# The four largest experts of a mixture-of-experts layer in several visits each, with small experts between them

**Profile.** How to read it: one execution, slowest core, us unless ns; L and a number is a source line. 1 busy time by engine, 2 the same in 40 slices (tenths; PEclk the granted TensorE clock), 3 DMA queues, 4 the chain that set the end, 5 groups by cost and what they waited for, 6 DMA issues and landing times.

```text
span 1670.1 us, 48785 instructions
## 1 busy us (share of the span) xinstructions
PE 1454.3 (87%) x19907; PEld 831.6 (50%) x19907; DVE 775.1 (46%) x1882; ACT 304.1 (18%) x844; POOL 531.6 (32%) x535
## 2 busy tenths in 40 slices
PE   2899998989969899998989899999897897897880
PEld 1456565565445455555555455555453454453440
DVE  3897475633554344344444343444342343342436
ACT  4231275532211111011111110111011010110100
POOL 3067998308012232222222222222221221221210
PEclk7999999979859999999999999999998998998995
DMA  9532224881827931949696989899999999999997
GB/s 260 182 51 51 82 58 112 290 233 69 333 94 300 417 150 58 416 180 369 266 402 263 413 361 415 360 373 416 415 415 416 415 416 416 415 416 415 417 407 280
DMA packets 108483, 493.23 MB, mean 295 GB/s; under 512 B 17776, under 2 KB 22176, under 8 KB 71808
## 3 DMA queue, kind: packets, MB, share of 16 engines
q1 hardware_dynamic: 98080, 468.55, 72.3%
q0 software_dynamic: 8416, 16.98, 2.8%
q10 hardware_dynamic: 1888, 6.30, 1.1%
HBM read 474.18 MB, written 17.84 MB: 295 GB/s over the span
## 4 chain that ended last, share of the span: by engine, by line
PE 52%; DMA 27%; SPq 10%; DVE 7%; ACT 2%; issue 2%; ACTq 0%; POOLq 0%; DVEq 0%
DMA w_ring<-mlp_w 22%; PE bank L1869 20%; PE bank L1851 11%; SPq L441 6%; PE bank L1549 3%; SPq L437 3%; PE bank L1718 3%; PE bank L1643 2%; DMA ada_half<-ada_w 2%; DMA x_all<-x 1%; PE bank L1887 1%; PE bank L1843 1%; DVE in_ops L969 1%; PE bank L1652 1%; PE bank L1831 1%
## 5 line engine op out<-in xcount | busy, mean ns | idle before, releaser
L1869 PE MATMUL bank<-w_ring,xs_T 128*32 128x256 f32 x10240 | 615.5, 393 | 51.7 <-DMA w_ring<-mlp_w 51.7
L1869 PEld LDWEIGHTS bank<-w_ring,xs_T 128*32 128x32 f32 x10240 | 333.7, 114 | 294.3 <-DMA w_ring<-mlp_w 75.0
L664 POOL DMA_INDIRECT xs<-h_rows,row_idx x82 | 189.0, 2305 | 748.5 <-DVE row_idx L1390 707.6
L1851 PE MATMUL bank<-w_ring,act_T 128*32 128x256 f32 x5120 | 325.4, 392 | 44.6 <-DMA w_ring<-mlp_w 44.5
L1851 PEld LDWEIGHTS bank<-w_ring,act_T 128*32 128x32 f32 x5120 | 151.6, 112 | 153.2 <-DMA w_ring<-mlp_w 47.3
L1411 DVE TENSOR_SCALAR glu<-bank 128x128 f32<-128x128 f32 x160 | 46.6, 291 | 378.9 <-PE bank L1869 378.9
L969 DVE TENSOR_TENSOR slot_onehot<-iota_slots,slots 128x2048 bf16<-128x2048 f32 x83 | 189.4, 2281 | 0.0
L944 ACT ACTIVATE sigmoid<-glu 128x128 f32<-128x128 f32 x160 | 49.0, 306 | 723.1 <-DVE glu L1411 723.1
L685 POOL DMA_INDIRECT ys_rows<-y_rows_sb,row_idx x80 | 82.0, 1025 | 145.8 <-DVE y_rows_sb L969 143.6
L1385 DVE TENSOR_REDUCE row_idx_f<-bank 128x1 f32<-128x3 f32 x82 | 13.2, 160 | 191.5 <-PE bank L1831 191.5
L948 ACT ACTIVATE act_T<-bank 128x128 f32<-128x128 f32 x160 | 44.3, 277 | 279.7 <-PE bank L1887 279.7
(11 more groups left out here) (352 smaller groups left out, 1564.8 us busy)
## 6 DMA issues: line engine op xcount, KB each, us to landing
w_ring<-mlp_w SPq DMA_DIRECT2D x384, 1024.0 KB, 22.4
ada_half<-ada_w SPq DMA_DIRECT2D x16, 1024.0 KB, 6.7
dense_ring<-w_in SPq DMA_DIRECT2D x4, 2048.0 KB, 9.6
dense_ring<-ada_w SPq DMA_DIRECT2D x3, 2048.0 KB, 31.3
final_rows<-ys_rows SPq DMA_DIRECT2D x4, 1024.0 KB, 18.0
final_rows<-ys_rows SPq DMA_DIRECT2D x2, 2048.0 KB, 13.9
ada_slab<-ada_w SPq DMA_DIRECT2D x1, 2048.0 KB, 41.3
state_ir<-state_ri SPq DMA_DIRECT2D x4, 512.0 KB, 5.3
```

Of the source, the lines that this page charges most:

```text
L664: pool.indirect_dma_start(out=xs[:], out_offset=None, in_=h2_v, in_offset=bass.IndirectOffsetOnAxis(ap=idx[:, 0:1], axis=0), bounds_check= ...
L1851: last = mm(bk[BLK * j:BLK * j + BLK, 0:ZW], x(h0 + i), w[:, i, ZW * j:ZW * j + ZW], start=False, stop=(stop and i == 1))
L1869: last = mm(bank[q][BLK * j:BLK * j + BLK, 0:ZW], x_part(k), wring[n % SLOTS][:, q, ZW * j:ZW * j + ZW], start=False, stop=(k == KT - 1))
```

**Old kernel.**

- median of 3 runs: 1681.12 us (1677.32 to 1681.61)
- profiled execution, its own time: 1672.17 us
- its span: 1670.1 us
- TensorE matmul busy: 1454.3 us (87%)
- VectorE busy: 775.1 us (46%)
- GpSimd busy: 531.6 us (32%)
- chain that ended last, TensorE: 52%
- chain that ended last, DMA: 27%, of which the weight slots 22%
- HBM traffic over the span: 295 GB/s mean
- blocks of 32 rows (scatters of results): 80

**Task.**

```python
def expert_ffn(xb, w1, b1, w2, b2):
    z = xb @ w1 + b1
    x_glu = jnp.minimum(z[..., ::2], SWIGLU_LIMIT)
    x_lin = jnp.clip(z[..., 1::2], -SWIGLU_LIMIT, SWIGLU_LIMIT)
    act = x_glu * jax.nn.sigmoid(SWIGLU_ALPHA * x_glu) * (x_lin + 1.0)
    return act @ w2 + b2

def moe(h, router_w, router_b, mlp1_w, mlp1_b, mlp2_w, mlp2_b):
    ...
    logits = (ht @ router_w + router_b).astype(jnp.float32)
    top_vals, top_idx = lax.top_k(logits, TOP_K)
    gates = jax.nn.softmax(top_vals, axis=-1)
    ...
x = x + g2 * moe(h2, ...)      # x: (1, 512, 1024), w1: (1024, 2048), w2: (1024, 1024), fp32, 32 experts
```

**Modification.**

- Rank 0 (most tokens) is worked off in 4 visits, ranks 1 to 3 in 3 visits each; block number j of an expert in m visits belongs to visit j mod m. Between two visits of a large expert comes one visit of a small one. After that the remaining experts alternate, small and large, and the smallest is last.
- The weights of a large expert stay in their 12 slots from its first visit to its last. Slots are given out from a table worked out when the program is built: chunk n takes the slot of the chunk that the (n - 24)th last use frees.
- There are 24 slots; the last consists of two halves in different places, loaded by two transfers. Space for it comes from smaller tables: the one-hot comparison is 128x512 and not 128x2048 (one column for each of 32 rows, spread to 128 rows by one more small matmul in each block), the sigmoid goes to PSUM, and one of the gate buffers is single.
- The routing stage before the loop makes a start for each visit, in more operations on VectorE and GpSimd.
- In a block, the 16 row-number matmuls and the transposes of the gathered rows change places on TensorE, and ScalarE copies the gathered rows out after the second half of the activation.

```diff
-MAXB = S * TOPK // BLK + E
...
-SLOTS = len(SLOTS_KIB)
+SPLIT_KIB = (128, 188)
+SLOTS = len(SLOTS_KIB) + 1
 UNUSED = 4096.0
-assert all((E * CPE - 1 - i) % SLOTS not in (16, 17) for i in range(CPE))
+SPLIT = (4, 3, 3, 3)
+PMAX = max(SPLIT)
+NEVER = 64.0
+
+
+def visit_order():
+
+    small = list(range(len(SPLIT), E - FIXED))[::-1]
+    final = small.pop(0)
+    order = [E - 1]
+    for big, parts in enumerate(SPLIT):
+        for i in range(parts):
+            if i or big == 0:
+                order.append(small.pop(0))
+            order.append(big)
+    while small:
+        order.append(small.pop(0))
+        if small:
+            order.append(small.pop())
+    return order + [final]
+
+
+ORDER = visit_order()
+V = len(ORDER)
+MAXB = S * TOPK // BLK + V
+RANKS = list(dict.fromkeys(ORDER))
+POS = [RANKS.index(r) for r in ORDER]
+PART_VISITS = [[v for v in range(V) if POS[v] == q] for q in range(E)]
+FREED = [(POS[v], c) for v in range(V) if PART_VISITS[POS[v]][-1] == v for c in range(CPE)]
+
+
+def chunk_slots():
+
+    slot, turn, loads = [], [], [0] * SLOTS
+    for n in range(E * CPE):
+        if n >= SLOTS:
+            q, c = FREED[n - SLOTS]
+            assert PART_VISITS[q][-1] < PART_VISITS[n // CPE][0]
+        slot.append(n if n < SLOTS else slot[CPE * q + c])
+        loads[slot[n]] += 1
+        turn.append(loads[slot[n]])
+    return slot, turn
+
+
+SLOT, TURN = chunk_slots()
+assert all(SLOT[E * CPE - 1 - i] not in (16, 17) for i in range(CPE))
...
+        wsplit = [at(f"w_split{i}", k, [P, 1024]) for i, k in enumerate(SPLIT_KIB)]
...
+        ohs = at("slot_onehot", K0 + 1.625, [P, NT * TOPK, BLK], BF16)
...
+        def w_half(slot, i):
+
+            return wsplit[i][:] if slot == SLOTS - 1 else wring[slot][:, i, :]
...
-                    sp.dma_start(wring[n % SLOTS][:].rearrange("p i n -> p (i n)"),
-                                 I["mlp1_w"][0, e, P * c:P * c + P, :].rearrange("o p n -> p (o n)")).then_inc(w_loaded[n % SLOTS], 16)
+                    src = I["mlp1_w"][0, e, P * c:P * c + P, :].rearrange("o p (i n) -> p (o i) n", i=2)
                 else:
-                    src = I["mlp2_w"][0, e, 256 * (c - W1P):256 * (c - W1P) + 256, :]
-                    sp.dma_start(wring[n % SLOTS][:], src.rearrange("o (i p) n -> p (o i) n", p=P)).then_inc(w_loaded[n % SLOTS], 16)
+                    src = I["mlp2_w"][0, e, 256 * (c - W1P):256 * (c - W1P) + 256, :].rearrange("o (i p) n -> p (o i) n", p=P)
+                if slot < SLOTS - 1:
+                    sp.dma_start(wring[slot][:], src).then_inc(w_loaded[slot], 16)
+                else:
+                    for i in range(2):
+                        sp.dma_start(wsplit[i][:], src[:, i, :]).then_inc(w_loaded[slot], 16)
...
-                e, c = (n - SLOTS) // CPE, (n - SLOTS) % CPE
-                if c == 0 or n == SLOTS:
-                    last_block = sp.value_load(nbi[0:1, E + e:E + e + 1], min_val=0, max_val=MAXB - 1)
+                q, c = FREED[n - SLOTS]
+                if c == 0:
+                    v = V + PART_VISITS[q][-1]
+                    last_block = sp.value_load(nbi[0:1, v:v + 1], min_val=0, max_val=MAXB - 1)
                 if n % CPE == 0:
                     expert = sp.value_load(eat[0:1, n // CPE:n // CPE + 1], min_val=0, max_val=E - 1)
                 sp.wait_ge(s["w_used"], last_block * CPE + (c + 1))
                 chunk(n, expert)
...
-                act.activation(sg[:, q, :], glu[:, q, :], ACT.Sigmoid, scale=1.702).then_inc(s["g_sg"], 1)
+                act.activation(bank[7][:, 0:GW], glu[:], ACT.Sigmoid, scale=1.702).then_inc(s["g_sg"], 1)
...
+                act_out(1, b * 2)
                 x_out(b + 2)
-                act_out(1, b * 2)
...
-            ch(dve.tensor_scalar(cmpt[:], thr[0:E, :], COL(5), None, ALU.is_lt))
-            ch(dve.tensor_reduce(COL(6), cmpt[:], AX.X, ALU.add))
-            ch(dve.tensor_scalar(COL(7), COL(6), 1.0, None, ALU.max))
-            dve.tensor_copy(nbB[:], COL(7).to_broadcast([E, P])).then_inc(s["route_in"], 1)
+            ch(dve.tensor_scalar(cmpt[:], thrm[:], COL(5), None, ALU.is_lt))
+            ch(dve.tensor_reduce(partn[:, 1, :], cmpt[:], AX.X, ALU.add))
+            ch(dve.scalar_tensor_tensor(partn[:, 2, :], partn[:, 1, :], 1.0, partn[:, 0, :], ALU.max, ALU.mult))
+            dve.tensor_copy(nbB[:], bc(partn[:, 2, :], 2, P, [E, PMAX, P])).then_inc(s["route_in"], 1)
 
             dve.wait_ge(s["part_mm"], 5)
-            ch(dve.tensor_copy(COL(8), bank[0][0:E, E:E + 1]))
-            dve.tensor_scalar(endB[:], COL(7).to_broadcast([E, P]), COL(8), None, ALU.add).then_inc(s["route_in"], 1)
-            ch(dve.tensor_copy(rt[:, 0, :], bank[0][:, 0:E]))
-            ch(dve.scalar_tensor_tensor(slotE[:], bc(rt[:, 0, :], 1, NT, [P, NT, E]), float(BLK),
-                                        bank[7][:, 0:NT * E].rearrange("p (t e) -> p t e", e=E), ALU.mult, ALU.add))
+            dve.tensor_copy(cvB[:], bank[2][0:V, P:2 * P]).then_inc(s["route_in"], 1)
+            ch(dve.tensor_copy(DF[:].rearrange("p a e -> p (a e)"), bank[0][:, 0:(2 * PMAX - 1) * E]))
+            ch.free(tt(dstep[:], DF[:, 1:PMAX], DF[:, 0:PMAX - 1], ALU.subtract))
+            ranks = bank[7][:, 0:NT * E].rearrange("p (t e) -> p t e", e=E)
+            for i in range(PMAX - 1):
+                ch.free(dve.scalar_tensor_tensor(later[:, i], bc(DF[:, PMAX + i], 1, NT, [P, NT, E]), float(BLK), ranks, ALU.mult, ALU.is_le))
+            ch.sync()
+            ch(tt(later[:], later[:], bc(dstep[:], 2, NT, [P, PMAX - 1, NT, E]), ALU.mult))
+            ch(dve.tensor_reduce(slotE[:], later[:].rearrange("p i t e -> p t e i"), AX.X, ALU.add))
+            ch(tt(slotE[:], slotE[:], bc(DF[:, 0], 1, NT, [P, NT, E]), ALU.add))
+            ch(dve.scalar_tensor_tensor(slotE[:], slotE[:], float(BLK), ranks, ALU.mult, ALU.add))
...
-                tt(ohs[:], bc(iotab[:], 1, NT * TOPK, [P, NT * TOPK, P]), bc(dslot[:], 2, P, [P, NT * TOPK, P]),
+                tt(ohs[:], bc(iotab[:], 1, NT * TOPK, [P, NT * TOPK, BLK]), bc(dslot[:], 2, BLK, [P, NT * TOPK, BLK]),
...
-                dve.wait_ge(s["idx_mm"], v)
-                dve.tensor_reduce(idf[:, 0:1], bank[6][:, 0:3], AX.X, ALU.add).then_inc(s["idx_sum"], 1)
-                dve.tensor_reduce(idf[:, 1:2], bank[6][:, 0:4], AX.X, ALU.add).then_inc(s["idx_sum"], 1)
+                dve.wait_ge(s["idx_mm"], v * 2 - 1)
+                dve.tensor_copy(rsel[:], bc(bank[6][0:4, 0:BLK], 1, TILES, [4, TILES, BLK])).then_inc(s["idx_sum"], 1)
+                dve.wait_ge(s["idx_mm"], v * 2)
+                dve.tensor_copy(idf[:], bank[6][:, P:P + 2]).then_inc(s["idx_sum"], 1)
...
-                    last = mm(bank[6][:, 0:4], ohs[:, q, :], tokid[:, q, :], start=(q == 0), stop=(q == NT * TOPK - 1))
+                    last = mm(bank[6][0:4, 0:BLK], tokid[:, q, :], ohs[:, q, :], start=(q == 0), stop=(q == NT * TOPK - 1))
                 last.then_inc(s["idx_mm"], 1)
+
+            def row_columns(v):
+                pe.wait_ge(s["idx_sum"], v * 2 - 1)
+                mm(bank[6][:, P:P + 2], rsel[:].rearrange("p j r -> p (j r)"), pick[:], start=True, stop=True).then_inc(s["idx_mm"], 1)
...
-                w = wring[n % SLOTS]
-                pe.wait_ge(w_loaded[n % SLOTS], 16 * (n // SLOTS + 1))
+                pe.wait_ge(w_loaded[SLOT[n]], (32 if SLOT[n] == SLOTS - 1 else 16) * TURN[n])
                 for i in range(2):
                     for j in range(TILES):
-                        last = mm(bk[BLK * j:BLK * j + BLK, 0:ZW], x(h0 + i), w[:, i, ZW * j:ZW * j + ZW], start=False, stop=(stop and i == 1))
+                        last = mm(bk[BLK * j:BLK * j + BLK, 0:ZW], x(h0 + i), w_half(SLOT[n], i)[:, ZW * j:ZW * j + ZW], start=False, stop=(stop and i == 1))
...
-            for e in range(E):
-                if e == FIXED:
+            for v, e in enumerate(POS):
...
+                end = pe.value_load(nbi[0:1, v:v + 1], min_val=v + 1, max_val=MAXB)
                 with pe.Fori(start, end) as b:
                     pe.wait_ge(s["x_ev"], b + 1)
                     up(e)
                     act_turn(0, b)
-                    x_turn(b + 2)
+                    rows(b + 3)
                     pe.wait_ge(s["y2_ev"], b + 1)
                     biased(bank[2], e, 2048)
                     down(0, b, e)
                     act_turn(1, b)
-                    rows(b + 3)
+                    row_columns(b + 3)
+                    x_turn(b + 2)
                     down(1, b, e)
                 start = end
...
```

More of the change, by code:

```diff
@@ L206, in program, with pack @@
         n2w = at("norm2_w", C + 28, [P, D])
[L207 to L213, removed]
+        packed = [C + 32, K0 + 0.5625]
+        def pack(name, shape, dt=F32, kept=0):
+            t = at(name, packed[kept], shape, dt)
+            packed[kept] += -(-int(np.prod(shape[1:])) * (2 if dt == BF16 else 4) // 32) / 32
+            assert packed[0] <= 132 and packed[1] <= K0 + 1.625
```

(143 more changed lines are left out.)

33 lines of the change are left out of this document (13 added, 20 removed).

**Predicted.** The prediction took TensorE and the weight transfers to limit the expert phase in turns. From 1681 us, minus 65 us for earlier loading, plus 5 us for longer routing, it summed to 1621 us and predicted 1620 us, range 1595 to 1648 us.

**Outcome.** Change in run time: -5.4%.

The changed kernel takes 1584.79 us (median of 10 runs, 1570.81 to 1594.83) against 1675.81 us for the kernel before in the same 10 rounds; the ratio is 0.9461, 95% interval 0.9414 to 0.9508. It is 91 us faster, faster than forecast, and outside the range given.

A forecast was written before the change was run, and what follows sets the result against it.

The forecast's parts named there:

- The mechanism: Expert phase: loading moves into the early stretch where transfers stood still, running at about 80% there; gain about 65 us.
- the size of the loss: Expert phase, 575 to 1634 us: 1059 us less 968 us for 79 blocks leaves about 91 us lost to weights.
- The forecast gain: Whole kernel: about 65 us gained in the expert phase, against some 5 us for longer routing; 1681 to 1621 us.
- The second failed step: TensorE's two products in the expert phase: idled 51.7 and 44.5 us for weights, set beside the 91 us loss.
- the block: Expert loop on TensorE: 16 row matmuls stay, one more behind them; the block's 12.26 us stays within 0.2 us.
- Stalls of 20 to 30 us: Later expert phase, 17 experts: 515 to 535 us of transfers against about 540 us of TensorE, 20 to 30 us stalls left.
- The routing: Before the expert loop, on the path: longer routing adds some 5 us.
- The one-hot comparison: VectorE, off the path: falls from 2.28 us to about a quarter, but VectorE isn't the limit.
- The strongest way to a slower kernel: Expert loop: too little lookahead room, row matmuls lengthen blocks by over 1 us; about 1700 us; slower given 0.05.

**Why the time fell further than predicted.**

**The cause of the result.** TensorE lost 157 us to weight loading in the expert phase of the kernel before and loses 40 us after the change; that is 117 us regained. Against it stand 21 us from longer blocks (80 blocks at 12.53 us, not 12.26 us) and about 4 us from the longer routing: 117 - 21 - 4 = 92 us, and 91 us were measured (1675.8 to 1584.8 us). The main cause is the interleaving: with the small experts taken from between the visits of the large ones, and all else of the change kept, the kernel took 1657.6 us, 73 us more (69 us by the ratios to the kernel before). The 24th slot is worth 27 us: with the interleaving undone, 23 slots in place of 24 took 1684.3 us. All the rest of the change, the smaller tables and the lighter work in a block included, gained nothing: that last kernel is about 8 us slower than the kernel before.

**The mechanism was right.** The prediction said that transfers stop early, while a large expert with many blocks holds its slots, and that TensorE then waits late, while experts have few blocks; visits in turn would let DMA load a small expert during each part of a large one. It took DMA for 80% busy in the early part; at 600 to 650 us it is 91%, and over the whole phase it rose from 88% to 97%, with the same work of about 1000 us. SyncE's longest wait for a slot fell from 82.5 to 23.1 us, short enough for the chunks already issued to keep DMA busy. That DMA and TensorE would then be nearly balanced is so: after the change the phase takes 1039 us, DMA needs about 1000 us of it and TensorE alone 999 us.

**The step that failed: the size of the loss.** The prediction let the expert phase begin at about 575 us with 79 blocks to come, and so took 91 us for lost. The first product starts at 490.7 us, and the phase has 80 blocks. The entries near 575 us in the chain of waits were only the first block behind a long transfer on that chain, not the first block of all; six blocks lay ahead of it, and the 79 were counted as if they all came after it, where 74 did. Without any reloads the kernel before needs 977 us for its phase and took 1134 us, a loss of 157 us. A count of matmuls by 50 us windows, or the first start of the product's row, would have shown it. The forecast gain was 60 us and 91 us were measured; the miss would have been larger had two errors not gone the other way: the longer blocks, at nothing in the sum, cost 21 us, and 40 us of the loss stayed where 20 to 30 us were left. That these took back part of the 66 us by which the loss was too small (157 - 91) is luck.

**The second failed step: waits alone were compared with the loss.** The prediction took the idle time ahead of the two products, 51.7 and 44.5 us, for the whole loss of 91 us. Waits for weights and gathered rows came to 102 us in the phase (1134 us, of which TensorE was busy 1032). The rest, 55 us, is slow clock: TensorE was busy 1032 us for work that takes 977 us without reloads, and the mean granted clock is 0.95 over the 1134 us, where 0.05 x 1134 is 57 us (an estimate from the row, rounded as the row is). Where loads are the limit, TensorE works in short pieces between waits, no wait longer than 2.4 us, and the clock falls to 1.2 GHz and comes back: eight first products took 0.64 us behind a wait of 1.07 us and 1.08 us behind the next wait of 1.81 us, and the mean clock is 0.91 from 1300 to 1500 us. In both kernels without reloads it is 2.4 GHz throughout (1.00). After the change the waits are 29 us and the clock is 0.99, which is 10 us, together 39 us of the 40 us measured. With 73 us of waits thus went 44 us of slow clock. The Trainium skill, "TensorE: Matmul & The Clock Gate", section "HAM oscillation — how this bites in real kernels", says that waits for DMA between short groups of matmuls let the clock fall back, so that the next group starts slow. This case's trace agrees: 0.91 in the stretch of many short waits, 1.00 where there are none.

**A term that was missing: the 24th slot.** The prediction gave it nothing. Its 27 us are part of the 117 us regained, and no gain on top of them. It is not one chunk once: it seems that each time the transfers stop with all slots full, one more chunk has gone out by then. Eight such stops of more than 10 us, at 2.5 us a chunk, are 20 us; 23 us in the phase and 27 us in the time were measured, and with visits in a row the stops end 2.6 us earlier from the second on, then 5.5, 8.1 and so on up to 20.3 us at the eighth. It is also what makes the interleaving possible, as a small expert has to be held whole beside a large one, 12 + 12 slots.

**A term of the wrong size: the block.** The prediction kept the block within 0.2 us and put nothing for it into the sum. It grew by 0.27 us, 21 us over the phase without reloads. Issuing the added row-number matmul twice added 0.22 us to each block, and moving the transposes back to their old place took off 0.02 us; so this matmul is most of the growth, if it costs what its copy costs, and the stretch in which it lies did grow from 0.70 to 0.94 us. TensorE is full there (busy 999 of 999 us without reloads), so nothing hides it. The rest, 0.05 us or 4 us in all, wasn't followed up.

**What held.** Stalls of 20 to 30 us were left in the sum, and 29 us of waits are there; with the clock, by which the loss of 157 us is counted too, it is 40 us, which is more than was left. The routing was taken at 5 us: from the start of the last top-k operation on VectorE to the first product it took 16.2 us before and 19.7 us after, and counted from the mixer's last stage 38 and 39 us before and 42 to 43 us after, so about 4 us more. The one-hot comparison fell from 2.28 to 0.68 us and changed nothing in the pace: TensorE was full without it. The strongest way to a slower kernel, no room for lookahead and row matmuls over 1 us longer, didn't come; the room of 12 slots is just enough, since a part of a large expert and a small one together, three blocks or 38 us, take longer than 12 loads, 30 us.

**What to carry to other kernels.**

When one engine is the limit in one part of a phase and loading in another, compare the phase with the sum of the loads and with the sum of the compute, and order the work so that both rates are even; the gain is bounded by the loss against the larger sum. Take that loss from the first and last start of the product's own rows and the number of blocks, not from where the chain of waits begins, and count the slow clock with the waits. A prefetch slot can be worth about one load for each time that the transfers stop with all slots full (here 8 times 2.5 us, with 23 us measured in the phase), not one load in all. It is the long stops that cost: the same 229 us of waiting for slots, in waits of up to 23 us and not up to 76 us, let DMA's share of the phase rise from 0.90 to 0.97.

**What the runs showed of the hardware that was not expected.**

- Waits of at most 2.4 us each between groups of matmuls were enough to bring the granted clock to 0.91 over 200 us, and the slow clock cost 55 us in the kernel before on top of 102 us of waiting.
- DMA moved 413 to 415 GB/s while TensorE was 98% busy with matmuls at clock 1.00: from 1100 to 1500 us of the changed kernel the two were full together, and neither visibly slowed the other: in the kernel before DMA moved 415 GB/s from 1300 to 1500 us with TensorE 86% busy. The block's pace of 12.53 us was the same with the transfers (394 GB/s mean over 700 to 900 us) and without reloads.
- The one matmul that spreads 32 row numbers to 128 rows, which the trace shows as two weight loads of 4 by 128 and two products of 2 columns, costs 0.22 us of TensorE's time when it is issued once more.
- The stages ahead of the experts scatter by more than the change's own cost there: the first product started between 487.2 and 508.7 us in the profiles of one and the same code ahead of it.
